# Seven-product slabs of a macaron FFN: all four sums of weight quarters formed on GpSimd

### What is the reference?

```python
def swiglu(h, w_in, w_out):
    g, u = jnp.split(h @ w_in, 2, axis=-1)
    return (jax.nn.silu(g) * u) @ w_out

def ffn_sublayer(x, g, shift, scale, gate, w_in, w_out):
    return x + FFN_RES * gate * swiglu(modulate(rms_norm(x, g), shift, scale), w_in, w_out)
```

### What was edited?

The two accumulating transfers become two more tensor additions of GpSimd. The sum of three still waits for the first sum, through the same semaphore, and ScalarE's third part waits for the second sum. The quarter that an accumulating transfer added onto, until now loaded a second time into its destination, is loaded once: a slab's load shrinks from five quarters (1.25 MB) to four (1.0 MB).

```diff
-        row_added = [sem(f"row_added{i}") for i in range(2)]
+        row_added = sem("row_added")
...
                 sp.wait_ge(lo_ready, wait)
-                sp.dma_start(extra[:, p, QUARTER:3 * QUARTER], blocks(1, 3)).then_inc(fast_loaded[p], 16)
+                sp.dma_start(extra[:, p, 2 * QUARTER:3 * QUARTER], blocks(2, 3)).then_inc(fast_loaded[p], 16)
                 sp.dma_start(raw[:, p, 0:2 * QUARTER], blocks(0, 2)).then_inc(raw_loaded[p], 16)
                 sp.dma_start(raw[:, p, 2 * QUARTER:3 * QUARTER], blocks(3, 4)).then_inc(fast_loaded[p], 16)
...
                 a22, s1, a12, s4 = (raw[:, p, c * QUARTER:(c + 1) * QUARTER] for c in range(4))
                 s2, s3, a11 = (extra[:, p, c * QUARTER:(c + 1) * QUARTER] for c in range(3))
-                pool.dma_start(s3, a11, accum_op=ALU.add).then_inc(col_added, 16)
-                pool.dma_start(s1, a22, accum_op=ALU.add).then_inc(row_added[p], 16)
-                pool.wait_ge(col_added, 16 * (n + 1))
+                pool.tensor_tensor(s3, a11, s1, ALU.add).then_inc(col_added, 1)
+                pool.tensor_tensor(s1, s1, a22, ALU.add).then_inc(row_added, 1)
+                pool.wait_ge(col_added, n + 1)
                 pool.tensor_tensor(s2, s3, a22, ALU.add).then_inc(three_added, 1)
                 pool.wait_ge(three_added, n + 1)
                 pool.tensor_tensor(s4, s2, a12, ALU.add).then_inc(four_added, 1)
...
                 if part == 2:
-                    act.wait_ge(row_added[p], value_at(i, 8, 16 * (n // 2 + 1)))
+                    act.wait_ge(row_added, value_at(i, 1, n + 1))
```

### Where does the old version spend its time?

How to read it: one execution, slowest core, us unless ns; L and a number is a source line. 1 busy time by engine, 2 the same in 40 slices (tenths; PEclk the granted TensorE clock), 3 DMA queues, 4 the chain that set the end, 5 groups by cost and what they waited for, 6 DMA issues and landing times.

```text
span 1634.1 us, 24988 instructions
## 1 busy us (share of the span) xinstructions
PE 1609.3 (98%) x9342; PEld 1405.4 (86%) x9342; DVE 1196.8 (73%) x1961; ACT 637.2 (39%) x898; POOL 191.6 (12%) x136
## 2 busy tenths in 40 slices
PE   9999999999999999999999999999999999999998
PEld 6788888889877798888888898899889898999997
DVE  5878777778498678777787786488658687666665
ACT  3321222124688532222212333245334456543433
POOL 0000000000598100000000000044133011000000
PEclk8999999999999999999999999999999999999999
DMA  8754555543211235555555434357456332155552
GB/s 324 279 196 182 206 193 191 183 167 112 94 53 53 78 117 212 189 206 200 178 187 208 149 119 165 110 135 180 134 127 172 108 116 72 65 182 198 189 197 77
DMA packets 53351, 257.47 MB, mean 158 GB/s; under 512 B 6048, under 2 KB 6176, under 8 KB 34848
## 3 DMA queue, kind: packets, MB, share of 16 engines
q1 hardware_dynamic: 49248, 249.18, 42.9%
q0 software_dynamic: 4032, 7.34, 2.7%
HBM read 248.11 MB, written 1.05 MB: 152 GB/s over the span
## 4 chain that ended last, share of the span: by engine, by line
PE 88%; DVE 5%; POOL 3%; ACT 2%; issue 2%; DMA 0%; DVEq 0%; SPq 0%; POOLq 0%; ACTq 0%
PE ps L1992 10%; PE ps L2156 10%; PE ps L2157 10%; PE ps L2163 10%; PE ps L1993 10%; PE ps L1994 10%; PE ps L2190 8%; PE ps L2721 5%; PE ps L2019 4%; PE ps L2727 2%; POOL spare L668 2%; PE ps L2340 1%; DVE w_lo L1430 1%; PE ps L2252 1%; PE ps L2636 1%
## 5 line engine op out<-in xcount | busy, mean ns | idle before, releaser
L2156 PE MATMUL ps<-a_hi,w_hi 128*128 128x512 f32 x736 | 286.7, 389 | 0.8 <-ACT w_hi L901 0.8
L2157 PE MATMUL ps<-a_lo,w_hi 128*128 128x512 f32 x736 | 286.4, 389 | 0.0
L1430 DVE TENSOR_TENSOR w_lo<-raw,w_hi 128x2048 fp32r<-128x2048 f32 x98 | 224.0, 2286 | 31.7 <-ACT w_hi L741 14.2
L1992 PE MATMUL ps<-h_hi,w_lo 128*128 128x512 f32 (+1 forms) x648 | 235.2, 363 | 3.2 <-DVE w_lo L1430 3.1
L1994 PE MATMUL ps<-h_hi,w_hi 128*128 128x512 f32 (+1 forms) x648 | 233.5, 360 | 0.0
L1993 PE MATMUL ps<-h_lo,w_hi 128*128 128x512 f32 (+1 forms) x648 | 233.4, 360 | 0.0
L2163 PE MATMUL ps<-a_hi,w_lo 128*128 128x512 f32 x736 | 174.3, 389 | 0.0
L2156 PEld LDWEIGHTS ps<-a_hi,w_hi 128*128 128x128 f32 x736 | 138.1, 188 | 30.2 <-issue 0.8
L2163 PEld LDWEIGHTS ps<-a_hi,w_lo 128*128 128x128 f32 x736 | 138.2, 188 | 28.7
L2157 PEld LDWEIGHTS ps<-a_lo,w_hi 128*128 128x128 f32 x736 | 138.2, 188 | 28.6
L895 ACT ACTIVATE work<-ps 128x512 f32<-128x512 f32 x52 | 31.1, 598 | 326.5 <-PE ps L2163 313.5
(11 more groups left out here) (395 smaller groups left out, 3219.5 us busy)
## 6 DMA issues: line engine op xcount, KB each, us to landing
raw<-wstream SPq DMA_DIRECT2D x132, 1024.0 KB, 5.3
mring<-wmod SPq DMA_DIRECT2D x144, 512.0 KB, 3.5
spare<-wstream SPq DMA_DIRECT2D x11, 1024.0 KB, 4.8
extra<-wstream SPq DMA_DIRECT2D x14, 512.0 KB, 3.7
raw<-wstream SPq DMA_DIRECT2D x14, 512.0 KB, 5.1
raw<-wstream SPq DMA_DIRECT2D x14, 256.0 KB, 5.2
extra<-extra POOLq DMA_DIRECT2D x14, 256.0 KB, 3.4
raw<-raw POOLq DMA_DIRECT2D x14, 256.0 KB, 4.3
```

The source lines that it names most:

```text
L1430: dve.tensor_tensor(w_lo[:, slot], raw[:, slot], w_hi[:, slot].bitcast(F32), ALU.subtract).then_inc(lo_ready, 1)
L1992: pe.matmul(dst, lhs_lo, rhs_hi, start=start, stop=False, skip_group_check=True)
L2156: pe.matmul(bank, hi, a_hi[:, k, 0:nt], start=k == 0, stop=False, skip_group_check=True)
L2157: pe.matmul(bank, hi, a_lo[:, k, 0:nt], start=False, stop=False, skip_group_check=True)
```

### How fast was the old version?

| quantity | value |
|---|---|
| median of 3 runs | 1636.75 us (1635.64 to 1636.81) |
| the profiled execution, its own time | 1636.13 us |
| its span | 1634.1 us |
| TensorE matmul busy | 1609.3 us, 98% of the span |
| VectorE busy | 1196.8 us, 73% |
| ScalarE busy | 637.2 us, 39% |
| GpSimd busy | 191.6 us, 12% |
| moved by DMA | 257.47 MB, mean 158 GB/s |

### Faster or slower?

Run time stayed within half a per cent, up by 0.4%.

The changed kernel takes 1643.12 us (median of 6 runs, 1642.24 to 1645.09) against 1636.78 us (median of 6, 1635.64 to 1637.36): 6.34 us slower, a ratio of 1.004 with a 95% interval of 1.003 to 1.005. The profiled execution took 1645.09 us, span 1643.0 us; it is the slowest of the six. Why the median lost a little less than the stage of this trace is not traced.

A forecast was written before the change was run, and what follows sets the result against it. TensorE was taken to bound the stage, with seven products in a 10.08 us slab. Stalls of 0.8 to 1.5 us in ten slabs, about 10.5 us on an unchanged 1636.5 us, gave 1647 us, between 1638 and 1655.

The forecast's parts named there:

- the removed transfers free no time: Seven-product slabs: TensorE has no idle time in a 10.08 us slab, so transfers that go free no time by themselves.
- line 1473 is the place of the loss: VectorE's combination, awaited by TensorE before a slab's last product: 0.2 us of slack, then 0.8 to 1.5 us of stall.
- does not come much earlier: Three-sum, ready 5.1 us after the landing: would need about 4.1 us undisturbed, but VectorE's operations in between delay it.
- The mutual exclusion: VectorE's two-SBUF-input operations and GpSimd's sums exclude each other: 5.7 plus 5.2 us, together 10.9 against a slab's 10.08 us.
- The size: Stall at the last product: 0.8 to 1.5 us in each of ten slabs, 8 to 15 us, about 10.5.
- The strongest way to no loss: Smaller load lands perhaps 1.2 us sooner, two sums fall into the slab before; time stays 1636.5 us (within 0.2%: 0.13).

### Why was the prediction right, and where its size was off?

The forecast was 1647 us in a range of 1638 to 1655, slower with a chance of 0.82; 1643.12 us was measured. The main cause of the loss of 6.34 us is that GpSimd's sums read SBUF and so shut out VectorE's operations with two SBUF inputs, in whose queue stands the combination that TensorE needs before its last product (line 1473). What shows it: with the two added sums replaced by GpSimd writes that read nothing, 2.32 us of them ahead of the same two remaining sums, the kernel took 1636.18 us, against 1636.87 us for the kernel before in neighbouring runs, a difference within the noise.

**That the removed transfers free no time** was right. Without the transfers and with 11 MB less traffic the kernel took its old time when the sums read nothing.

**That line 1473 is the place of the loss** was right. The prediction read 0.2 us of slack there from a trace in which TensorE waited for nothing. It was less: in the slab that was read the line ended at 1101.65, and the last product's weight load, which awaits it too, began at 1101.70 and its first multiplication at 1101.80. After the change TensorE waited ten times in the stage, each time for this line; before, not once. Ten was the forecast number of slabs.

**That the sum of three weight quarters (the three-sum), for which ScalarE and VectorE wait, does not come much earlier** was right. It was ready 4.61 us after a slab's opening on average over the ten slabs, against 4.73 us before. Nor was its time what counted: with the row sum moved behind it, so that the three-sum came one operation sooner (2.75 us after the opening), the kernel still took 1643.09 us. Before the change VectorE had waited for the high part of the three-sum, about 0.6 us, in four of the ten slabs; after it, its queue was late without waiting.

**The mutual exclusion** of VectorE and GpSimd, on operations of VectorE with two SBUF inputs, was right. A split that takes 1.22 us alone took 2.31, a multiplication of 0.69 us took 1.80, each beginning inside a GpSimd sum; operations that read PSUM kept their 0.41 us. The Trainium skill says the same on the page "SBUF — State Buffer", section "Who interferes with whom": "A DVE instruction with two SBUF inputs contends with a GpSimd instruction that reads SBUF", and not with one that only writes it. Both halves agree with the traces: a multiplication inside a memset of GpSimd kept 0.69 us, and the next split, beside a reading sum, took 2.33.

**The size was the term that was off**: the forecast was 0.8 to 1.5 us of stall a slab, about 10.5 us in all. The ten slabs measured 0.4 to 1.5 us, 0.77 on average, 7.75 us in the trace, and 6.34 us in the medians (the profiled execution is the slowest of its six). Two things in the step were wrong. First, it added loads: 5.7 us of VectorE's and 5.2 us of GpSimd's exclude each other, and 10.9 us do not fit into 10.08. A balance of loads gives neither the loss nor its threshold: with one of the two sums left a transfer, so with three reading sums, 9.6 us by the same count, the kernel still lost 4.28 us (1641.15). Second, it took the 0.2 us as VectorE's whole margin and set the new delay against it. But before the change the operations ahead of line 1473 had already been held up by 0.7 to 1.9 us in a slab by the two sums of GpSimd (time beyond what they take alone), without a stall: in the slabs with the least of it VectorE still had those 0.6 us of waiting for the three-sum to give. Set against a slab without any hold-up, VectorE has some 1.9 us of margin. The ten slabs of each trace agree: the twenty with at most 1.9 us of hold-up (the kernel before, and the one with writes in place of the added sums) did not stall (slabs of 10.06 to 10.11 us); the twenty with 2.0 to 3.7 us (three sums and four) stalled 0.1 to 1.5 us, which is the hold-up less 1.9 to 2.2 us. Four sums held VectorE up by 2.3 to 3.7 us a slab, so that most of the delay was covered.

**The strongest way to no loss** was that 1.0 MB lands sooner than 1.25 MB and the sums move into the end of the slab before. The landing did become quicker: from the issue of a slab's first load to the first GpSimd instruction 5.55 us (1099.73 to 1105.28) where it was 6.71 (1096.63 to 1103.34). But a load is issued only when VectorE has finished the split that frees its buffer, and that split is now itself held up, so that much of the 1.2 us is given back: seen from the slab's opening by line 1482, the first sum begins 0.9 us ahead of it in one slab (1105.28 to 1106.22) and 0.2 us ahead in the two after (1116.71 to 1116.96, 1127.71 to 1127.92), where the first GpSimd instruction had come 0.1 and 0.4 us ahead before the change. One sum at most falls into the end of the slab before; the other three still meet VectorE's two-input operations.

### What carries over to other kernels?

An engine with 12% of its span busy is not free to take more work if its operations hold up those of another engine that has little slack: with four sums of 1.3 us on GpSimd a single operation of VectorE ran up to 1.1 us longer, while writes that read nothing cost it nothing. Before moving work there, find the last operation of the other engine's queue that the bounding engine awaits, and add up the delays ahead of that one operation, in order; the total load of a period against its length misleads (9.6 us in a slab of 10.08 us still lost 4.28 us in all). And an accumulating transfer that looks slow (3.4 us from issue to landing for a sum of 1.3) may be the cheap one, when it takes less from the engine that is near its limit: in the kernel before, the multiplication of line 1485 kept its 0.69 us beside the issue of a transfer.

### What was not expected of the hardware?

While VectorE had two-input operations in an unbroken row, a GpSimd sum that came to wait behind it did not get in between them. In the kernel before, GpSimd's timeline shows one three-sum of

```profile
1076.00 5.78 POOL L716 TENSOR_TENSOR extra<-extra,raw 128x512 f32<-128x512 f32 x1 [1.69 <-DMA extra<-extra]
```

where the same sum takes 1.29 us elsewhere; VectorE ran two-input splits one after another from 1074.26 until 1080.62, and the sum ended 1.2 us after that. In the kernel with one transfer the same sum took 6.92 us beside the same row. But it is no rule that the sum has to wait for the end of the row. In the kernel after, a sum of GpSimd was already running when the row began at 1075.03, and the next two sums did get in between:

```profile
1074.80 1.31 POOL L714 TENSOR_TENSOR raw<-raw 128x512 f32<-128x512 f32 x1
1076.06 2.29 POOL L716 TENSOR_TENSOR extra<-extra,raw 128x512 f32<-128x512 f32 x1
1078.42 2.16 POOL L718 TENSOR_TENSOR raw<-extra,raw 128x512 f32<-128x512 f32 x1
```

There the first pair of VectorE's splits took 4.39 us in place of 2.35. So whoever waits is not sure of the next turn, and it can wait for several operations; what decides between the two cases is open.
